# Latent attention: softmax denominators added up on VectorE, a third output bank, evacuations on ScalarE, scaling on GpSimd

## The edit

The matmuls with ones on every weight block are gone. VectorE copies a slot's first weights Pm into an f32 buffer and adds each later step's into it (128 x 516 elements), then closes the slot with three operations of 258 columns: the sum of both halves in f32, the same in bf16, and the rest, in bf16. Three steps after the slot's last step two matmuls with ones on these two bf16 parts put the denominators into bank 7, which the projections share. Bank 6 becomes a third output bank. ScalarE evacuates qn, kn and vm with Copy, VectorE keeps qr and the small sums; POOL scales the output by the gain. Projections keep out of steps 0, 2, 10, 16 and 19 of a head, so that up to 17 units lie in 15 steps, and qr comes ahead of the sums of squares.

```diff
@@ -599,6 +599,9 @@
     sqm = AR.alloc("sqm", [128, 4, CH], BF16)
+    acc = [AR.alloc(f"acc{i}", [128, 2, CH], F32) for i in range(2)]
+    dsum = AR.alloc("dsum", [128, CH], F32)
+    dhl = [AR.alloc(f"dhl{i}", [128, 2, CH], BF16) for i in range(2)]
...
@@ -897,31 +900,44 @@
             munits += [(h, "qn", n) for n in range(4)]
+        if h < 7:
+            munits += [(h, "qr", n) for n in range(4)]
         munits += [(h, "ss", h - 1) if h > 0 else (h, "SS", 7)]
         if h < 7:
-            munits += [(h, kind, n) for kind in ("qr", "kn") for n in range(4)]
+            munits += [(h, "kn", n) for n in range(4)]
         if h < 4:
             munits += [(h, "vm", n) for n in range(4 * h, 4 * h + 4)]
     munit_no = {u: i for i, u in enumerate(munits)}
+
+    DEN_LAG = 3
+    ustep = [q for q in range(1, 19) if q not in (2, 10, 16)]
     mplace = {}
     for h in range(8):
         mine = [u for u in munits if u[0] == h]
         for i, u in enumerate(mine):
-            q = 5 if h == 7 else i * 19 // len(mine)
+            q = 9 if h == 7 else ustep[i * len(ustep) // len(mine)]
             mplace.setdefault(20 * h + q, []).append(munit_no[u])
...
+    def last_of(t):
+        s, j = mhead[t % 20]
+        return j == NKB[s] // 2 - 1
+
+    def den_slot(t):
+        q = t - DEN_LAG
+        return mslot(q)[3] if 0 <= q < NT and last_of(q) else None
+
+    s_acc, s_dsum, s_dhl, s_den = sem("weights_added"), sem("den_added"), sem("den_split"), sem("den_matmul")
...
     def c_pool():
-        pool.wait_ge(s_pje, unit_no[(7, "kn", 3)] + 1)
-        for h in range(1, 8):
+        def weights(h):
...
+
+        pool.wait_ge(s_pje, unit_no[(7, "kn", 3)] + 1)
+        weights(1)
+        weights(2)
+        for h in range(8):
+            for i in range(4):
+                c = 4 * h + i
+                pool.wait_ge(s_om, c + 1)
+                pool.tensor_scalar(oT_ml[:, h, SLOTS[i], :], om[c % 2][:], gp[:, GOMLA + h:GOMLA + h + 1], None, ALU.mult).then_inc(s_omg, 1)
+                if i == 2 and h + 3 < 8:
+                    weights(h + 3)
 
...
-    def munit_evac(u, b):
+    def munit_evac_act(u, b):
         h, kind, n = munits[u]
         i = (h + 1) % 2
+        if kind not in ("qn", "kn", "vm"):
+            return
+        act.wait_ge(s_mu, u + 1)
+        if h > 0 and kind in ("qn", "kn"):
+            act.wait_ge(s_s, 20 * h)
+        if kind == "qn":
+            act.activation(qn[i][:, n, 0:CH], PS(b, 0, CH), AF.Copy).then_inc(s_mue, 1)
+        elif kind == "kn":
+            act.activation(kn[i][:, n * 512:(n + 1) * 512], PS(b, 0, 512), AF.Copy).then_inc(s_mue, 1)
+        else:
+            act.activation(vm[1][:, n, :], PS(b, 0, 512), AF.Copy).then_inc(s_mue, 1)
...
+    def munit_evac_dve(u, b):
+        h, kind, n = munits[u]
+        i = (h + 1) % 2
+        if kind not in ("qr", "SS", "ss"):
+            return
         dve.wait_ge(s_mu, u + 1)
-        if h > 0 and kind in ("qn", "qr", "kn"):
-            dve.wait_ge(s_s, 20 * h)
-        if kind == "qn":
-            dve.tensor_copy(qn[i][:, n, 0:CH], PS(b, 0, CH)).then_inc(s_mue, 1)
-        elif kind == "qr":
+        if kind == "qr":
+            if h > 0:
+                dve.wait_ge(s_s, 20 * h)
             dve.tensor_tensor(qr[i][:, n, 0:CH], PS(b, 0, CH), CSo[:, n, :], ALU.mult).then_inc(s_mue, 1)
-        elif kind == "kn":
-            dve.tensor_copy(kn[i][:, n * 512:(n + 1) * 512], PS(b, 0, 512)).then_inc(s_mue, 1)
-        elif kind == "vm":
-            dve.tensor_copy(vm[1][:, n, :], PS(b, 0, 512)).then_inc(s_mue, 1)
...
-        for t in range(NT + 2):
+        used, dens = 0, 0
+        for t in range(NT + DEN_LAG):
...
             q = t - 2
-            if q >= 0:
+            if 0 <= q < NT:
                 h, s, j, c = mslot(q)
                 pe.wait_ge(s_p, q + 1)
-                if j == 0:
-                    if c >= 2:
-                        pe.wait_ge(s_om, c - 1)
-                    if c >= 1:
-                        pe.wait_ge(s_rl, c)
+                if j == 0 and c >= 3:
+                    pe.wait_ge(s_om, c - 2)
                 for e in range(2):
                     kb = 2 * j + e
-                    mm(PS(4 + c % 2, 0, CH), vm[h // 4][:, kb, (h % 4) * 128:(h % 4 + 1) * 128], Pm[q % 3][:, e, :],
+                    r = mm(PS(4 + c % 3, 0, CH), vm[h // 4][:, kb, (h % 4) * 128:(h % 4 + 1) * 128], Pm[q % 3][:, e, :],
                        start=(kb == 0), stop=(kb == NKB[s] - 1))
-                for e in range(2):
-                    kb = 2 * j + e
-                    r = mm(PS(6, 0, CH), cbf[:, ONES, :], Pm[q % 3][:, e, :], start=(kb == 0), stop=(kb == NKB[s] - 1))
                 r.then_inc(s_pv, 1)
+            d = den_slot(t)
+            if d is not None:
+                pe.wait_ge(s_dhl, 2 * d + 2)
+                pe.wait_ge(s_mue, used)
+                if d > 0:
+                    pe.wait_ge(s_rl, d)
+                mm(PS(7, 0, CH), cbf[:, ONES, :], dhl[d % 2][:, 0, :], start=True, stop=False)
+                mm(PS(7, 0, CH), cbf[:, ONES, :], dhl[d % 2][:, 1, :], start=False, stop=True).then_inc(s_den, 1)
+                dens = d + 1
             for u in mplace.get(t, []):
                 pe.wait_ge(s_mue, u)
+                if dens > 0:
+                    pe.wait_ge(s_rl, dens)
                 munit_mm(u, 7)
+                used = u + 1
         pe.wait_ge(s_omh, 8)
         pe.wait_ge(s_mue, len(munits))
+        pe.wait_ge(s_rl, 32)
         for k in range(8):
             mm(PS(7, 2 * k, 2 * k + 2), sqm[:, k // 2, 2 + 128 * (k % 2):130 + 128 * (k % 2)], cbf[:, ONES, 0:2], start=True, stop=True)
         mm(PS(7, 16, 18, 0, 8), sqmH[:].rearrange("p a b -> p (a b)"), cbf[:, ONES, 0:2], start=True, stop=True).then_inc(s_mu, 1)
 
...
     def c_act():
-        for t in range(NT + 4):
+        for t in range(NT + DEN_LAG + 2):
             if t < NT:
                 act.wait_ge(s_s, t + 1)
                 if t >= 3:
                     act.wait_ge(s_pv, t - 2)
+                    act.wait_ge(s_acc, t - 2)
                 b = 2 * (t % 2)
                 act.activation(Pm[t % 3][:], psA[:, b:b + 2, 0:CH], AF.Exp, scale=SC_ML).then_inc(s_p, 1)
-            q = t - 2
-            if 0 <= q < NT and last_of(q):
-                h, s, j, c = mslot(q)
-                act.wait_ge(s_pv, q + 1)
-                if c >= 2:
-                    act.wait_ge(s_om, c - 1)
-                act.activation(rd[c % 2][:], PS(6, 0, CH), AF.Ln).then_inc(s_rl, 1)
-                act.wait_ge(s_rl, c + 1)
-                act.activation(rd[c % 2][:], rd[c % 2][:], AF.Exp, scale=-1.0).then_inc(s_rd, 1)
-            q = t - 3
-            if 0 <= q < NT and last_of(q):
-                h, s, j, c = mslot(q)
-                act.wait_ge(s_om, c + 1)
+            d = den_slot(t)
+            if d is not None:
+                act.wait_ge(s_den, d + 1)
+                if d >= 2:
+                    act.wait_ge(s_om, d - 1)
+                act.activation(rd[d % 2][:], PS(7, 0, CH), AF.Ln).then_inc(s_rl, 1)
+                act.wait_ge(s_rl, d + 1)
+                act.activation(rd[d % 2][:], rd[d % 2][:], AF.Exp, scale=-1.0).then_inc(s_rd, 1)
+            d = den_slot(t - 1)
+            if d is not None:
+                h, s = d // 4, SLOTS[d % 4]
+                act.wait_ge(s_om, d + 1)
                 if h > 0:
                     act.wait_ge(s_mue, munit_no[(h, "ss", h - 1)] + 1)
-                act.activation(sqm[:, s, :], om[c % 2][:], AF.Square).then_inc(s_omq, 1)
+                act.activation(sqm[:, s, :], om[d % 2][:], AF.Square).then_inc(s_omq, 1)
+            for u in mplace.get(t, []):
+                munit_evac_act(u, 7)
 
     def c_dve():
-        for t in range(NT + 4):
+        for t in range(NT + DEN_LAG + 3):
+            q = t - 1
+            if 0 <= q < NT:
+                h, s, j, c = mslot(q)
+                dve.wait_ge(s_p, q + 1)
+                if j == 0:
+                    if c >= 2:
+                        dve.wait_ge(s_dhl, 2 * c - 2)
+                        dve.wait_ge(s_dsum, c - 1)
+                    dve.tensor_copy(acc[c % 2][:], Pm[q % 3][:]).then_inc(s_acc, 1)
+                else:
+                    dve.wait_ge(s_acc, q)
+                    dve.tensor_tensor(acc[c % 2][:], acc[c % 2][:], Pm[q % 3][:], ALU.add).then_inc(s_acc, 1)
+                if last_of(q):
+                    dve.wait_ge(s_acc, q + 1)
+                    if c >= 1:
+                        dve.wait_ge(s_dhl, 2 * c)
+                    if c >= 2:
+                        dve.wait_ge(s_den, c - 1)
+                    dve.tensor_tensor(dsum[:], acc[c % 2][:, 0, :], acc[c % 2][:, 1, :], ALU.add).then_inc(s_dsum, 1)
+                    dve.tensor_tensor(dhl[c % 2][:, 0, :], acc[c % 2][:, 0, :], acc[c % 2][:, 1, :], ALU.add).then_inc(s_dhl, 1)
+                    dve.wait_ge(s_dsum, c + 1)
+                    dve.wait_ge(s_dhl, 2 * c + 1)
```

(35 more changed lines are left out.)

## What the kernel has to compute

```python
def mla_attention(q_nope, q_rope, k_nope, k_rope, v):
    ...
        s_nope = jnp.einsum('bqhd,bkhd->bhqk', q_nope[:, q0:q_end], k_nope[:, :q_end])
        s_rope = jnp.einsum('bqhd,bkd->bhqk', q_rope[:, q0:q_end], k_rope[:, :q_end])
        scores = (s_nope.astype(jnp.float32) + s_rope.astype(jnp.float32)) * scale
        ...
        p = jax.nn.softmax(jnp.where(mask, scores, -jnp.inf), axis=-1)
        outs.append(jnp.einsum('bhqk,bkhd->bqhd', p.astype(v.dtype), v[:, :q_end]))
```

## Baseline

| what | value |
|---|---|
| time, median of 3 | 2008.09 us (2006.43 to 2010.42) |
| profiled execution | 2015.21 us, span 2014.2 us |
| TensorE busy over the span | 1852.7 us (92%) |
| VectorE busy | 793.3 us (39%) |
| ScalarE busy | 770.6 us (38%) |
| POOL busy | 96.4 us (5%) |
| chain that ended last | PE 83%, DMA 7%, DVE 4%, ACT 3%, issue 3% |

### Profiler output for the unedited kernel

One profiled execution on the slowest core, in us unless ns is written; L12 is line 12 of the kernel. 1 busy time (PEld: TensorE's weight loads), 2 busy tenths in 40 slices (PEclk: granted clock), 3 DMA queues, 4 the chain that ended last, 5 costly groups with the idle time before them and its releaser, 6 DMA issues.

```text
span 2014.2 us, 36519 instructions; the slowest of 8 cores (1996.9 to 2014.2 us)
## 1 busy us (share of the span) xinstructions
PE 1852.7 (92%) x13752; PEld 1323.5 (66%) x13752; DVE 793.3 (39%) x1118; ACT 770.6 (38%) x1252; POOL 96.4 (5%) x185
## 2 busy tenths in 40 slices
PE   1678999999998899989989999999999998999994
PEld 0335777777775667764458888888888884444441
DVE  3565144444446433325554444444444441101122
ACT  2444366666678555554652222222222220101110
POOL 0000000000000000000000000000000001000000
PEclk7788999999999999999999999999999999999997
DMA  9334211212002840004454445454544556744446
GB/s 203 123 100 67 43 22 23 43 23 43 12 12 41 129 66 8 8 26 129 138 127 86 74 75 79 69 84 69 80 74 74 82 88 127 109 79 74 76 125 186
DMA packets 41768, 155.81 MB, mean 77 GB/s; under 512 B 4600, under 2 KB 6008, under 8 KB 39160
## 3 DMA queue, kind: packets, MB, share of 16 engines
q0 software_dynamic: 28048, 97.00, 31.3%
q1 hardware_dynamic: 13552, 56.49, 9.5%
HBM read 233.69 MB, written 16.78 MB: 124 GB/s over the span
## 4 chain that ended last, share of the span: by engine, by line
PE 83%; DMA 7%; DVE 4%; ACT 3%; issue 3%; SPq 0%; ACTq 0%; DVEq 0%; POOLq 0%
PE psA L1367 15%; PE psB L1367 15%; PE psA L1482 6%; PE psB L1482 6%; PE psB L711 5%; PE psB L716 4%; DMA out<-xo 3%; PE psB L713 2%; PE psA L1164 2%; PE psA L1166 2%; DMA xa<-x_p 2%; PE psA L788 2%; PE psA L769 2%; PE psA L1003 2%; PE psB L1019 2%
## 5 line engine op out<-in xcount | busy, mean ns | idle before, releaser
L1367 PE MATMUL psA<-h2T,wu 128*128 128x258 bf16 x2752 | 309.7, 273 | 0.5 <-DVE Y L1402 0.5
L1367 PE MATMUL psB<-h2T,wu 128*128 128x258 bf16 x2752 | 309.7, 273 | 0.0
L1367 PEld LDWEIGHTS psA<-h2T,wu 128*128 128x128 bf16 x2752 | 269.2, 98 | 34.2 <-issue 0.8
L1367 PEld LDWEIGHTS psB<-h2T,wu 128*128 128x128 bf16 x2752 | 269.3, 98 | 33.5
L878 DVE TENSOR_TENSOR Am<-EZ,EC 128x516 bf16<-128x516 f32 x160 | 111.4, 696 | 208.3 <-ACT EC L842 208.1
L1378 ACT ACTIVATE A<-psB,gp_s 128x1032 f32<-128x1032 f32 x44 | 53.4, 1214 | 252.8 <-PE psB L1367 250.3
L1378 ACT ACTIVATE A<-psA,gp_s 128x1032 f32<-128x1032 f32 x44 | 53.3, 1212 | 213.2 <-PE psA L1367 209.6
L1045 ACT ACTIVATE Pm<-psA 128x516 bf16<-128x516 f32 x160 | 95.7, 598 | 92.6 <-PE psA L1006 48.2
L842 ACT ACTIVATE EC<-psA 128x516 f32<-128x516 f32 x160 | 96.0, 600 | 89.0 <-PE psA L788 88.9
L1394 DVE SCALAR_TENSOR_TENSOR A<-psB,gp_s,A 128x1024 f32<-128x1024 f32 x44 | 56.5, 1284 | 185.3 <-ACT A L1378 185.3
L1482 PE MATMUL psA<-wdp,G 128*128 128x512 bf16 x528 | 122.1, 385 | 5.9 <-DVEq L163 5.9
(11 more groups left out here) (241 smaller groups left out, 2808.0 us busy)
## 6 DMA issues: line engine op xcount, KB each, us to landing
wu<-wup_p POOLq DMA_DIRECT2D x88, 512.0 KB, 9.1
wdp<-wdn_p POOLq DMA_DIRECT2D x44, 512.0 KB, 6.3
xa<-x_p SPq DMA_DIRECT2D x32, 512.0 KB, 9.9
wo<-w_o POOLq DMA_DIRECT2D x4, 2048.0 KB, 18.8
xr<-x_own SPq DMA_DIRECT2D x8, 1024.0 KB, 9.3
x1s<-yv SPq DMA_DIRECT2D x8, 1024.0 KB, 6.2
xo<-x1s SPq DMA_DIRECT2D x16, 512.0 KB, 4.9
out<-xo SPq DMA_DIRECT2D x16, 512.0 KB, 5.8
```

What stands on the lines that cost most here:

```text
L1367: r = mm(PS(4 * hh + s, 0, CH), wu[i][hh][:, k, :], h2T[:, k, s, 0:CH], start=(k == 0), stop=(k == 15))
```

## Timing with the edit

The kernel now needs 1.9% more time.

The kernel became slower: 2047.08 us against 2008.09 us, ratio 1.0190 (1.0177 to 1.0203).

The account below looks back on a forecast made before the run. TensorE was taken to bound the stage: 28 us less leaves about 172 us of work, plus about 41 us of waits instead of 33, makes 213 us for 233, a gain of 20: kernel 1988 us, range 1976 to 2005.

Parts of the forecast that it names:

- 28 us less work on TensorE: Attention stage: 320 denominator matmuls removed, 64 added; 256 x 0.11 = 28 us less, leaving TensorE about 172 us of work.
- 8 us of new waits: Attention stage: waits shrink little and some are new, so about 41 us of waits were allowed instead of 33.
- some pairs share a step and the bank: First four heads: 17 projection units in 15 steps, so some pairs share; counted within the 41 us of waits.
- The loads: Attention stage: VectorE 171 us, with adds of about 0.70 and closings of about 0.36 us each; ScalarE 167 us.
- The last head, where the prediction had VectorE as the longest: Last head, without projections: VectorE now takes longest; no separate size given.
- The way to the other side: Attention steps: late VectorE frees weight buffers and qr's evacuation late; 1.5 us steps, stage 240, kernel 2015 us; slower 0.11.

## Looking back

### Why the prediction was wrong

It forecast 1988 us, a gain of 20 us, from 28 us less work on TensorE and 8 us of new waits. The kernel took 2047.08 us, 39 us more than before. Two terms of the sum failed: the new waits, which were far larger, and the gain.

**The main cause, not forecast: the denominators moved into the projections' bank.** It costs in two ways of about equal size. The closing matmuls, ScalarE's reading of them and the projection units must take turns on one bank; and to keep the units out of those steps, 17 of them were put into 15 of a head's 20 steps (the places), so that in four heads two steps, 1 and 9, hold a pair, whose second unit waits for the first's evacuation. With the denominators in a bank of their own (and two output banks again) the change ran at 1.0113 of the time before; with single units on the shared bank at 1.0102; with both put back, while VectorE's adds, ScalarE's evacuations and POOL's scaling stayed, at 0.9994 (0.9984 to 1.0004). So the shared bank and the places together are the whole 39 us: by these ratios 0.8 to 1.1% (15 to 22 us) for the bank, 0.9 to 1.2% (18 to 24 us) for the places. The third output bank went and came with the sharing; no run shows what it is worth by itself. Of the places' cost some quarter (7.0 of 25.5 us on one core) lies in three heads without pairs.

The prediction saw the pairs ("some pairs share a step and the bank") and gave them part of the 8 us for all new waits; this is the term that was mis-sized. It did not follow what stands ahead of an evacuation in its engine's queue: on ScalarE the square of the output, which waits for VectorE's multiplication, which waits behind the closing of the next slot (the three operations that end its sum). Step 1 of the third head took 4.8 us for 1.6; with the evacuation put ahead of the square it took 2.7, and the kernel 2033.04 us. In step 9 it is the evacuation of qr that stands behind the closing of a slot on VectorE, 1.22 us, and then the pair's own, 0.69 us.

**The clock is a small part.** Over the steps the granted clock was 0.93 on core 5, against 0.99 before. But with single units on the shared bank it was 0.99 and the kernel still took 1.0102 of the time, and with pairs and a separate bank two heads at 1.00 had the stalls of 3.8 and 3.6 us. In the changed kernel core 3, at 0.95, needed 257.4 us for its steps and core 5, at 0.93, 259.5; at that rate, an estimate, the fall from 0.99 to 0.93 makes some 6 of the 33 us.

**The gain was taken at 28 us; alone it is worth 10.** The prediction multiplied 256 matmuls by their pitch of 0.11 us, as if TensorE's work were the pace. With these matmuls left out of the kernel before, and nothing put in their place, the time fell by 9.9 us (ratio 0.9951, 0.9933 to 0.9969). In the steps with a kn or vm unit the pace is the round trip of the projection bank, two matmuls, evacuation, next unit: 1.71 us with the 256 matmuls and without them; without them TensorE waits for VectorE ahead of each unit. A head with 17 units lost 0.4 of the 3.5 us of work that left it. The last head, with one unit, lost 1.6 of 3.5, so something else paces it, which is open. TensorE's busy share of 93% in the stage hid this, since matmuls in flight count as busy: each is shown for 0.27 us while they start every 0.11.

The Trainium skill says in Perfetto Trace Analysis, section Matmuls, that independent matmul groups should rotate through PSUM banks so that one's evacuation overlaps the next one's matmuls. The runs agree as far as they go: the denominators in a bank of their own were worth 15 to 22 us. No run rotated the projection units.

**The rest of the miss.** Of the 59 us between forecast and time, the gain makes some 18, the bank and the places 31 beyond the 8 allowed. The remaining 9 or so are what is left of the change with bank and places put back: it gained about 1 us where the matmuls alone gained 10. Five of them are the end of the stage (below); the others are not assigned.

**The loads were sized right, and do not set the pace.** VectorE and ScalarE were put at 171 and 167 us in the stage; the trace after shows 163 and 162. The adds took 0.697 us for 0.70; the closing operations took 0.43 for the 0.36 read off a one-input operation. With half of each add left out, 34 us less work on VectorE, the ratio was 1.0174 (1.0125 to 1.0224), not distinguishable from 1.0190, and the steps were 8 us shorter in the profile. The last head, where the prediction had VectorE as the longest, took 22.9 us for 20.3 (core 5), and 22.3 with bank and places put back; what holds it was not traced.

**The way to the other side, as the prediction put it, had the right sign and the wrong mechanism.** It had steps of 1.5 us and a kernel of 2015 us because VectorE would free the weight buffers late. The steps came to 1.6 us on average (259.5 us for 160), but the exponentials waited only 1.0 us in all for VectorE's adds; that the steps came near is luck, and the kernel was 32 us slower still.

**The end of the stage was left out.** From the last exponential to the next stage's first matmul it took 6.7 us and takes 12.0. The last slots' denominators come three steps later and through VectorE, and then the barrier opens late. Waits at the barrier before and after (engine, line, awaited: us in total, times, longest):

```profile
ACT rso L1217 <- DVEq L163: 1.4, 1, 1.4
...
DVE oH L1273 <- DVEq L163: 0.2, 1, 0.2
```

```profile
ACT rso L1281 <- POOLq L163: 4.4, 1, 4.4
...
DVE oH L1337 <- POOLq L163: 3.0, 1, 3.0
```

VectorE was the last to come before, and now waits 3.0 us for POOL; read so, some 2.8 of the 5.3 us are that wait. With bank and places put back the steps are 6.4 us shorter than before the change, and this end takes 5 of them back. No run took the lag or POOL's scaling away by itself, so the split is only read from the trace.

### What to carry to other kernels

Before counting removed matmuls as time, look for the round trip that paces the step: if matmul, evacuation and next matmul share one bank, its length can be the step, as the 1.71 us here, and less work then makes TensorE wait more. When an evacuation is moved to another engine, read what stands ahead of it in that engine's order, and what that waits for. A bank that two producers share cost twice here, in their turns and in the schedule that was bent to keep them apart; the free bank was better spent on the denominators than on a third output (1.0113 against 1.0190).

### What was not expected of the hardware

POOL took 1.27 us on average, as the profile shows it, for the scaling of 128 x 258 elements that VectorE did in 0.356 us, 3.6 times as long. The Trainium skill's GPSIMD Engine Reference, section 4.1 Engine selection, has one-input elementwise work there at roughly line rate; at this size the trace does not agree. No run here tells a fixed cost of each instruction from the rate.

The barrier opened late behind POOL. Its last scaling in the profile:

```profile
930.29 0.94 POOL L957 TENSOR_SCALAR oT_ml<-om,gp_s 128x258 bf16<-128x258 f32 x1 [1.39 <-DVE om L1138]
```

It ends at 931.2 us, VectorE's last sums end at 932.1, and the first instruction behind the barrier starts at 935.1. What POOL does in these 3.9 us the trace does not show.

TensorE's granted clock fell to 0.50, its 1.2 GHz level, behind the pair in step 1, where it had stood idle for 2.21 us: scores came every 0.22 us. From 700 to 740 us it was 0.90 in the changed kernel, where the longest wait for an evacuation was 2.3 us, and 0.91 with pairs and a separate bank, where it was 2.5 us. With single units on the shared bank, where TensorE waits oftener but at most 0.8 us at a time, it was 1.00.
